# Second block's input projection: heads of 96 columns repacked into full tiles, the low rank's columns in four strips

**Profiler page.** One profiled execution on the slowest core, in us unless ns is written; L12 is line 12 of the kernel. 1 busy time (PEld: TensorE's weight loads), 2 busy tenths in 40 slices (PEclk: granted clock), 3 DMA queues, 4 the chain that ended last, 5 costly groups with the idle time before them and its releaser, 6 DMA issues.

```text
span 2204.3 us, 30158 instructions
## 1 busy us (share of the span) xinstructions
PE 2101.5 (95%) x10160; PEld 1693.0 (77%) x10160; DVE 1077.8 (49%) x1765; ACT 585.8 (27%) x1164; POOL 1294.6 (59%) x839
## 2 busy tenths in 40 slices
PE   7999899799999988999899999999999999999997
PEld 6877658688888866789888888888874467888885
DVE  4462555765552167356645555335337636555312
ACT  3112153332220044222432222000226724222100
POOL 6656446566667756532366666676664556666673
PEclk9999999999999999999999999999999999999998
DMA  5333263233333332211033333333420013333332
GB/s 168 96 95 88 74 78 119 86 96 95 95 96 114 105 124 87 80 50 54 30 93 98 95 95 95 105 105 95 143 87 1 1 58 95 96 95 95 97 106 74
DMA packets 55556, 196.21 MB, mean 89 GB/s; under 512 B 5955, under 2 KB 6099, under 8 KB 55220
## 3 DMA queue, kind: packets, MB, share of 16 engines
q1 hardware_dynamic: 50832, 183.00, 26.9%
q10 hardware_dynamic: 4644, 12.13, 2.7%
HBM read 189.08 MB, written 6.03 MB: 89 GB/s over the span
## 4 chain that ended last, share of the span: by engine, by line
PE 87%; DVE 8%; ACT 3%; issue 2%; POOL 0%; DMA 0%; DVEq 0%; ACTq 0%; SPq 0%; POOLq 0%
PE acc L766 26%; PE acc L769 25%; PE acc L770 25%; PE acc L972 3%; PE sc L995 2%; PE pp L1011 2%; DVE sqsum L1391 1%; PE acc L1207 1%; DVE rstd L1399 1%; DVE xlo L1450 1%; PE pp L898 1%; ACT sq L2126 0%; DVE s_m L1862 0%; ACT xhi L2158 0%; DVE qf L1726 0%
## 5 line engine op out<-in xcount | busy, mean ns | idle before, releaser
L695 POOL TENSOR_TENSOR wlo<-wraw,whi 128x1024 fp32r<-128x1024 f32 x341 | 836.4, 2453 | 28.4
L693 POOL TENSOR_SCALAR whi<-wraw 128x1024 fp32r<-128x1024 f32 x341 | 364.8, 1070 | 746.9 <-PE acc L766 689.6
L766 PE MATMUL acc<-xhi,whi 128*128 128x512 f32 x1808 | 716.8, 396 | 46.8 <-DVE xlo L1450 15.7
L770 PE MATMUL acc<-xlo,whi 128*128 128x512 f32 x1808 | 709.2, 392 | 0.0
L769 PE MATMUL acc<-xhi,wlo 128*128 128x512 f32 x1808 | 709.2, 392 | 0.0
L766 PEld LDWEIGHTS acc<-xhi,whi 128*128 128x128 f32 x1808 | 342.9, 190 | 128.8 <-issue 31.6
L769 PEld LDWEIGHTS acc<-xhi,wlo 128*128 128x128 f32 x1808 | 343.5, 190 | 72.6 <-issue 1.9
L770 PEld LDWEIGHTS acc<-xlo,whi 128*128 128x128 f32 x1808 | 342.9, 190 | 72.3
L766 PE MATMUL acc<-fhi,whi 128*128 128x512 f32 x528 | 205.4, 389 | 0.0
L769 PE MATMUL acc<-fhi,wlo 128*128 128x512 f32 x528 | 205.4, 389 | 0.0
L770 PE MATMUL acc<-flo,whi 128*128 128x512 f32 x528 | 205.4, 389 | 0.0
(11 more groups left out here) (366 smaller groups left out, 2487.3 us busy)
## 6 DMA issues: line engine op xcount, KB each, us to landing
wraw<-in_weights SPq DMA_DIRECT2D x341, 512.0 KB, 3.5
distances<-vr ACTq DMA_DIRECT2D x1, 3840.0 KB
toep<-distances ACTq DMA_DIRECT2D x4, 768.0 KB, 7.7
h<-in_x_t SPq DMA_DIRECT2D x4, 512.0 KB, 10.1
mem<-in_mem_t ACTq DMA_DIRECT2D x2, 1024.0 KB, 14.6
out_t<-h SPq DMA_DIRECT2D x8, 256.0 KB, 2.0
dmf<-in_sums ACTq DMA_DIRECT2D x1, 576.0 KB, 9.6
p_f<-in_p_t ACTq DMA_DIRECT2D x1, 512.0 KB, 3.3
```

Source lines behind the costliest of these rows:

```text
L693: nc.gpsimd.tensor_scalar(whi[:, j, :], wraw[:, j % RAW, :], 1.0, 1.0, ALU.mult, ALU.mult).then_inc(sem["w_hi"], 1)
L695: nc.gpsimd.tensor_tensor(wlo[:, j, :], wraw[:, j % RAW, :], plain(whi[:, j, :]), ALU.subtract).then_inc(sem["w_split"], 1)
L766: m = nc.tensor.matmul(o, a_hi, b_hi, start=start, stop=False)
L770: m = nc.tensor.matmul(o, a_hi, b_lo, start=False, stop=stop)
```

**Timings so far.**

| | us |
|---|---|
| median of 3 runs | 2209.98 |
| lowest, highest | 2203.82, 2216.01 |
| the profiled execution's own time | 2206.15 |
| its span | 2204.3 |
| PE busy in it | 2101.5 (95%) |
| POOL busy in it | 1294.6 (59%) |
| DVE busy in it | 1077.8 (49%) |
| ACT busy in it | 585.8 (27%) |

**Reference program.**

```python
GLA_HEADS, GLA_DK, GLA_DV, GLA_RANK = 4, 96, 192, 16
# columns of gla_w_in: q 384, k 384, v 768, g 768, lr 16, mq 256
q, k, v, g, lr, mq = split_cols(rmsnorm(h, norm_mix) @ gla_w_in, GLA_SIZES)
log_a = log_sigmoid(lr @ gla_w_gate_up + gla_b_gate) / 16.0
main = gla_mixer(q, k, v, log_a, g, gla_out_norm)    # four heads of q and k, 96 columns each
mo = mem_attention(mq, mem_kv)
h = h + concatenate([main, mo]) @ w_out
```

**Patch.** Queries and keys are packed anew on the host: each of three tiles holds one head's 96 columns and, in the last 32, a third of the fourth head. VectorE empties such a tile with two operations, one for each part. The low rank's 16 columns are padded to 32 and its eight pieces go to four strips of 32 columns of the array, two pieces to each strip; the four partial sums lie on four groups of 32 partitions, and the product with the gate's weights, which are laid out four times with zeros between, adds them over 128 partitions. The order of tiles becomes three of queries, one of keys, the low rank, two of keys, the gates, two of the memory's queries. The steps on `la` move behind the first of the last two tiles and the low part of `la` behind the second.

```diff
+QUAD = 32
...
+    def narrow(w, width):
+
+        pad = np.zeros((D, width), np.float32)
+        pad[:, :w.shape[1]] = w
+        u.extend(_pack(_moving(pad, 0, width)))
...
-    spread(starts(w, [2 * nk + 2 * nv], GR) + starts(w, range(0, 2 * nk, GDK), GDK)
-           + starts(w, [2 * nk + 2 * nv + GR + i * P for i in range(2)]))
+    q, k = (np.concatenate([x for j in range(GH - 1) for x in (
+        w[:, at + j * GDK:at + (j + 1) * GDK],
+        w[:, at + (GH - 1) * GDK + j * QUAD:at + (GH - 1) * GDK + (j + 1) * QUAD])], 1) for at in (0, nk))
+    spread(starts(q, range(0, nk, P)) + starts(k, [0]))
+    narrow(w[:, 2 * nk + 2 * nv:2 * nk + 2 * nv + GR], QUAD)
+    tiles(k, range(P, nk, P))
+    tiles(w, [2 * nk + 2 * nv + GR + i * P for i in range(2)])
...
+        def narrow(width):
+
+            nonlocal t, un
+            strips = P // width
+            open_tile(t)
+            pe.wait_ge(sem["w_split"], un + 1)
+            slot = un % RING
+            for first in range(0, KD, strips):
+                start, stop = first == 0, first == KD - strips
+                for a, b in ((whi, xhi), (whi, xlo), (wlo, xhi)):
+                    for g in range(strips):
+                        k = first + g
+                        m = nc.tensor.matmul(acc[g * width:(g + 1) * width, t % 4, :],
+                                             plain(a[:, slot, k * width:(k + 1) * width]), plain(b[:, k, :]),
+                                             start=start and a is whi and b is xhi, stop=stop and a is wlo,
+                                             skip_group_check=True)
+                        if start and g == 0 and a is whi and b is xhi:
+                            m.then_inc(sem["w_used"], 1)
+            m.then_inc(sem["acc_ready"], 1)
+            t += 1
+            un += 1
...
-        stationary(xhi, xlo, KD, 3)
+        narrow(QUAD)
+        stationary(xhi, xlo, KD, 2)
         pe.wait_ge(sem["lr_ready"], 1)
-        pe.wait_ge(sem["in_wg"], 16)
+        pe.wait_ge(sem["in_wg"], 16 * (P // QUAD))
         for i in range(TT):
             open_tile(t)
-            nc.tensor.matmul(bank(t, GH * GDK), lr[0:GR, i * P:(i + 1) * P], wg[0:GR, :],
+            nc.tensor.matmul(bank(t, GH * GDK), lr[:, i * P:(i + 1) * P], wg[:, :],
                              start=True, stop=True).then_inc(sem["acc_ready"], 1)
             t += 1
-        stationary(xhi, xlo, KD, 4)
+        stationary(xhi, xlo, KD, 2)
...
-        give(V.tensor_tensor(lr[0:GR, :], take(GR), rstd[0:GR, :], ALU.mult))
+
+        def queries(i):
+
+            a, own, third = take(), slice(0, GDK), slice(i * QUAD, (i + 1) * QUAD)
+            n.did(V.scalar_tensor_tensor(qg[own, i, :], a[own, :], GDK ** -0.5, rstd[own, :], ALU.mult, ALU.mult),
+                  sem["dve_step"], False)
+            give(V.scalar_tensor_tensor(qg[third, GH - 1, :], a[GDK:P, :], GDK ** -0.5, rstd[GDK:P, :], ALU.mult,
+                                        ALU.mult))
...
+        for i in range(GH - 1):
+            queries(i)
+        keys(0)
+        give(V.tensor_tensor(lr[:, :], take(), rstd[:, :], ALU.mult))
         n.tell(sem["lr_ready"])
...
+        for i in range(1, GH - 1):
             keys(i)
         for i in range(TT):
             give(V.tensor_tensor(la[:, i, :], take(P, GH * GDK), row[:, 0:GH * GDK], ALU.add))
...
-        for i in range(2, GH):
-            keys(i)
         flat = "p a b -> p (a b)"
-        dve.wait_ge(sem["gl_ln"], 1)
-        n.did(V.scalar_tensor_tensor(la[:, :, :].rearrange(flat), la[:, :, :].rearrange(flat), 0.0,
-                                     glt[:, :, :].rearrange(flat), ALU.min, ALU.subtract), sem["la_raw"])
         for i in range(2):
             if i == 1:
-                dve.wait_ge(sem["lah_ready"], 1)
-                n.did(V.tensor_tensor(lalo[:, :, :].rearrange(flat), la[:, :, :].rearrange(flat),
-                                      plain(lahi[:, :, :]).rearrange(flat), ALU.subtract), sem["la_ready"], False)
+                dve.wait_ge(sem["gl_ln"], 1)
+                n.did(V.scalar_tensor_tensor(la[:, :, :].rearrange(flat), la[:, :, :].rearrange(flat), 0.0,
+                                             glt[:, :, :].rearrange(flat), ALU.min, ALU.subtract), sem["la_raw"])
             give(V.scalar_tensor_tensor(mq1[:, i, :], take(), -MDH ** -0.5, rstd[:, :], ALU.mult, ALU.mult))
+        dve.wait_ge(sem["lah_ready"], 1)
+        n.did(V.tensor_tensor(lalo[:, :, :].rearrange(flat), la[:, :, :].rearrange(flat),
+                              plain(lahi[:, :, :]).rearrange(flat), ALU.subtract), sem["la_ready"], False)
...
-        load(wg[0:GR, :], wgate, "in_wg")
+        did(A.activation(wg[:, :].rearrange("p (a b) -> p a b", b=P), ones.unsqueeze(1).to_broadcast([P, GDK * GH // P, P]),
+                         ACT.Copy, scale=0.0))
+        for g in range(P // QUAD):
+            load(wg[g * QUAD:g * QUAD + GR, :], wgate, "in_wg")
```

More of the change, by code:

```diff
@@ L312 @@
 N_UNITS = (34 + 3 + 2 + 4 + 4 + 8 + U_FFN_UP + U_FFN_DOWN + 2 + 8
-           + 4 + 11 + 12 + 8 + U_FFN_UP + U_FFN_DOWN
+           + 4 + 9 + 12 + 8 + U_FFN_UP + U_FFN_DOWN
            + 8 + 4 + 4 + 4 + 9 + 8 + U_FFN_UP + U_FFN_DOWN)
 U_LATENT = 34 + 3 + 2 + 4
-U_MEMORY = U_LATENT + 4 + 8 + 4 + U_FFN_UP + U_FFN_DOWN + 2 + 8 + 4 + 11 + 12
+U_MEMORY = U_LATENT + 4 + 8 + 4 + U_FFN_UP + U_FFN_DOWN + 2 + 8 + 4 + 9 + 12
 U_BRANCH = U_MEMORY + 8 + U_FFN_UP + U_FFN_DOWN + 8 + 4 + 9 + 4
@@ L1791, in _, with keys @@
         factor(rstd[:, :])
-        give(V.tensor_tensor(lr[0:GR, :], take(GR), rstd[0:GR, :], ALU.mult))
-        n.tell(sem["lr_ready"])
[L1795 to L1804, removed]
+        def queries(i):
[4 more added lines that the diff above has]
+                                        ALU.mult))
+        def keys(i):
+            a, own, third = take(), slice(0, GDK), slice(i * QUAD, (i + 1) * QUAD)
+            n.did(V.tensor_tensor(kg[own, i, :], a[own, :], rstd[own, :], ALU.mult), sem["dve_step"], False)
+            give(V.tensor_tensor(kg[third, GH - 1, :], a[GDK:P, :], rstd[GDK:P, :], ALU.mult))
+        for i in range(GH - 1):
+            queries(i)
+        keys(0)
+        give(V.tensor_tensor(lr[:, :], take(), rstd[:, :], ALU.mult))
+        n.tell(sem["lr_ready"])
+        for i in range(1, GH - 1):
             keys(i)
```

**Predicted.** TensorE, with no idle time around the change, was taken to set the end; -16.5 + 2 + 0.75 + 2 - 1 = -12.75 us, of which 12 was kept: 2210 becomes 2198 us, range 2191 to 2205.

**Effect.** About level: a run takes 0.35% less time than it did.

| | before | after |
|---|---|---|
| median, us (17 runs each) | 2207.24 | 2201.89 |
| lowest to highest, us | 2203.82 to 2220.12 | 2199.29 to 2206.71 |
| the profiled execution's own time, us | 2206.15 | 2201.51 |
| its span, us | 2204.3 | 2199.4 |
| PE busy in it, us | 2101.5 | 2088.0 |

The ratio after to before is 0.9965 (95% interval 0.995 to 0.9979): 0.35% less, some 8 us, with an interval of 5 to 11 us. The medians lie 5.4 us apart.

What follows compares the result with a forecast made beforehand.

Steps and rivals of the forecast that it cites:

- the likeliest class: Whole kernel: faster by over 0.5%, chance 0.56; within 0.5% had 0.40, slower by over 0.5% had 0.04.
- Three steady tiles go, 16.5 us: TensorE around the change: eleven tiles become eight full ones and one in strips, removing three steady tiles of 5.5 us each.
- The strip tile costs 2 us: Low rank's tile: 24 matmuls, four side by side, add about 2 us; estimated bounds 1.4 us and 5.5 us.
- The tile opens 0.75 us later, behind two operations: Strip tile's opening: waits behind the reciprocal for two 0.7 us operations emptying the first query tile, instead of one; adds 0.75 us.
- The chain on glt and la, less covered, costs 2 us: Behind the gates: masks end at 17.5 us, two tiles cover 11 us, first filler would open at 15.7; waits about 2 us.
- Half of the low clock behind the gates goes, 1 us: Tile behind the gates: clock of 0.77 made it 7.4 us instead of 5.5; 128 rows may end that; half counted, 1 us.

**Why the prediction was right, and the terms that it had wrong.**

The forecast was 12 us less, 2198 us, in a range of 2191 to 2205, with a gain of over 0.5% as the likeliest outcome. Measured were 2201.9 us, 0.35% less: in the range, but the likeliest class was wrong. The closeness of 2201.9 to 2198 is in part luck: the forecast went out from 2210, the median of three runs, and the kernel before came out at 2207.2 in the same comparison. The main cause of what was measured: the packing takes two full tiles of 24 matmuls, 11 us, off TensorE in a stretch where TensorE sets the end, while the strips give almost nothing (5.28 us for a tile of 5.5). With the packing alone and the low rank in a full tile the kernel took 0.9962 of the time before, with the strips 0.9965. In the same rounds, packing alone took 2202.5 us, and the change, with its gate weights loaded later, 2202.2.

*Three steady tiles go, 16.5 us.* Right. TensorE had no idle time from the tile behind the first four to the last tile, before, and the tiles left still take 5.5 us each.

*The strip tile costs 2 us.* This is the step that failed: it took 5.28 us. The forecast took a profile line of eight records in 1.94 us for eight matmuls. They are four fp32 matmuls of two records each, 0.43 us a record, two halves at a time. The other line that it took, two records in 1.02 us on the full array, is one fp32 matmul by the code, and not two. Nor does its own count give 2 us: 24 x 1.94 / 8, on twice as many strips, is 2.9. The strips read their operands as fp32, too (the code's `plain`), where the full tiles read the same words as fp32r at 0.23 us a matmul. So a strip matmul takes 0.86 us, nearly four times as long, and four strips side by side win that back and no more: 24 x 0.86 / 4 = 5.2 us. The Trainium skill has this in FP8 and Floating Point Precision, TensorE Precision Notes: true fp32 takes four passes through the array. The trace agrees in sum: 0.86 us against 0.23. That the tile's length passes into the stage in full was shown by leaving out two of the three products: the tile fell to 1.88 us and the stretch from its opening to the first filler from 36.4 to 33.0 us. The time fell by 3.7 us by the medians of six runs each, which fits but is not clear of their spread.

*The tile opens 0.75 us later, behind two operations.* Right: it opens 1.51 us behind the end of the reciprocal, where it was 0.77.

*The chain on glt and la, less covered, costs 2 us.* Right: from the heads' scores to the first filler it takes 6.63 us where it took 4.72, 1.9 more, and TensorE waits there for VectorE's masks.

*Half of the low clock behind the gates goes, 1 us.* The direction was right, the size was half: all of it went. In all five profiles with gates over 128 rows the granted clock behind them is 1.00; in the three over 16 rows, the kernel before among them, it falls within 1 us, to 0.77 over a tile of 7.4 us. The five also have the strips, some 11 us ahead of the gates, and the three have not, so which of the two does it is not shown. Nor are the 1.9 us all a gain: in the packing alone, with the low clock, the wait for the masks was 1.0 us shorter, so the clock and the wait hide each other in part.

Summed as measured: -16.5 + 5.3 + 0.7 + 1.9 - 1.9 = -10.5 us; the profiles show 47.6 to 36.4 us for the stage, with the later opening -10.5. Against the forecast's sum of -12.75 the strips lost 3.3 us and the clock gave 0.9 back. Timed again beside each other the two kernels lay 10.3 us apart, 2213.1 and 2202.7. In the first comparison it was 5.4 by the medians, 8 by the ratio with 5 to 11 as its interval, so that one is in keeping with 10.5 as well.

The two first profiles, 4.9 us apart, hide half of it, as the stretch ahead of the changed tiles took 115.2 us before and 122.9 after. A theory that the four loads of the gate's weights did this fell: issued later, they left the time at 2202.2 us and the stretch at 122.0; left in place, in the one profile with the strips' products in turns, they went with a stretch of 115.8. Added to the kernel before, they went with a stretch of 122.1 in its profile, but left its time at 2210.0 against 2211.9. One part is seen: 1.6 us where the granted clock behind an idle 3.5 us was 0.80 in one profile and 1.00 in the other. Another is seen in VectorE's sums of squares. In the kernel before:

```profile
859.45 0.83 DVE L1388 COPY sqsum<-sq 128x512 f32<-128x512 f32 x1
```

In the kernel after, with GpSimd's split beside it:

```profile
862.65 2.39 POOL L707 TENSOR_TENSOR wlo<-wraw,whi 128x1024 fp32r<-128x1024 f32 x1
...
862.86 2.47 DVE L1423 COPY sqsum<-sq 128x512 f32<-128x512 f32 x1
```

The step on the sums that meets the split ends 0.3 us behind it and takes 1.6 us longer. Of the eight such steps from 859 to 891 us three took over 2 us after the change (2.47, 2.76 and 2.29) and one before (2.76). But their number does not follow the stretch alone: with the gate's weights loaded later there were two, in a stretch of 122.0 us. Both parts look like a matter of how the engines happen to stand to each other; no run shows what sets it. How often each kernel has it was not measured, so whether the change shifts the odds stays open.

**What to carry to other kernels.**

Before strips of the array are priced, look at the operand type in the code and count the records per matmul in the trace: a strip matmul in fp32 at 0.86 us, four at a time, does no more than fp32r on the full array at 0.23 us, however idle its columns are. Packing heads of 96 columns into full tiles is worth its whole tiles where TensorE sets the end (here two, 11 us), less the wait of the chains that those tiles covered (here 1.9 us). A profile pair can differ by 7 us ahead of the change; compare the stage from a common point, and time the kernels side by side.

**What the runs showed of the hardware.**

Matmuls on different strips pass each other. With the three products of a strip written one behind the other, the next strip's first product started 0.89 us after the first strip's first, and before the first strip's third; the tile took 8.9 us, where 24 matmuls one after another would be 24 x 0.86 = 20.6, and 14.6 if only neighbours on different strips overlapped (an estimate: seven of the 24 hidden). The Trainium skill says in TensorE: Matmul & The Clock Gate, The mechanism, that matmuls start and end strictly in order. For strips of this kernel the trace differs, and the measurement decides.

The granted clock behind the gates' fp32 matmuls went with the rows that they used: it fell to the lower of its two levels, 1.2 GHz, for a while in three profiles of three with 16 rows, and stayed at 2.4 GHz in five of five with 128, for gates of about the same length (2.8 and 2.6 us of matmuls). The profiles with 128 rows are also those with the strips, so that the rows alone do it is not shown.
